# The decay sums of block 1's scan as two products of rounded parts, spread by DVE and GpSimd

## The chip, the cores and the metric

The kernel runs on one core of a Trainium2 chip. The metric is the time of one execution on the device in microseconds (us), lower is better. The inputs are drawn at random with a fixed seed, the weights lie in HBM, and everything is computed in one launch.

## The reference

A transformer of one block of a first kind and two layers of a second, on 512 tokens of width 1024. The change lies in the state-space branch (SSD) of the first block, which works in chunks of 128 tokens with 16 heads of 64:

```python
def ssd_scan(x, dt, A, Bm, Cm):
    ...
    a = (dt * A).reshape(b, c, l, h).transpose(0, 3, 1, 2)
    a_cs = jnp.cumsum(a, axis=-1)
    ...
    seg = a_cs[..., :, None] - a_cs[..., None, :]
    Lmat = jnp.exp(jnp.where(causal, seg, -jnp.inf)).reshape(b, g, e, c, l, l)
    cb = jnp.einsum("bclgn,bcsgn->bcgls", Cc, Bc)
    y_diag = jnp.einsum("bcgls,bgecls,bcsgep->bclgep", cb, Lmat, xc)
    decay = jnp.exp(a_cs[..., -1:] - a_cs).reshape(b, g, e, c, l)
    states = jnp.einsum("bclgn,bgecl,bclgep->bcgepn", Bc, decay, xc)
    ...
```

What is summed here is `seg`: for each head and each pair of tokens (t, s) of a chunk, the sum of the decays `a` over the tokens from s + 1 to t.

## The kernel before

Almost all products are large: a weight chunk of 128 columns times the 512 tokens. Each is made as three products of rounded parts: weights and activations are split into a high part, rounded to the type fp32r, and a low part, the rest, and high times high, high times low and low times high are added up in PSUM (`product`, L784, and `product_thirds`, L796). The weights arrive by DMA from SP's queue in four slots; ScalarE (ACT) makes the high part (`high_at`, L729), DVE the low part (`low_at`, L734) and in later parts of the kernel GpSimd every second one (`low_pool`, L765). In block 1 GpSimd has nothing to compute up to the feed-forward part.

The scan of block 1 is interleaved by hand with such products. `ssd_steps` (L263) is the one list of steps from which the order of PE, the order of the PSUM banks and the marks for ACT and DVE are made: `fill(n)` puts n times 8 products of the convolution input and of the first merge (L796, L1027) between two steps. There are 16 steps n, four for each chunk c of 128 tokens, four heads each. From step 9 on there is one `fill` in a step and no longer two.

A step's path is this. `spread(n)` on DVE (L2147) writes `ta`, 128 tokens by 4 heads times 128 columns: the decay `avec` of each token and head, times the triangle `le`. `seg(n)` on PE (L2064) multiplies the triangle `gt` by it, in f32: this is the sum of decays for every pair of tokens. ACT takes the exponential (L2129, `dec`), DVE multiplies by `cbm` (L2229), which is the product of B and C with the causal mask. Every second step `pair` follows on PE: the diagonal part (L2073), the part from the state before (L2080) and the new state (L2087). On DVE the pair is finished by L2167, L2170 (`yoff`, `ytok`), L2180 and L2183 (`prev`). Each engine works through its own list in order. On DVE the low part of a weight chunk, the additions of the merge (L1091) and the turned-back output (L2196) stand between the steps. `ta` has two buffers, so `spread(n)` waits until `seg(n - 2)` is closed.

Ahead of the scan stands the end of the attention. DVE calculates `dt` and `avec` in small operations (`dt_end_dve`, L1952 to L1962), then combines the three attention groups: PE spreads the weights of the groups (`alpha`, L1592) and DVE multiplies and adds (L1833, L1836); ACT and DVE round the sum into `baH` (L1719) and `baL` (L1840). PE can spread the next weights only when DVE has freed a bank.

`st.s` gives an instruction a semaphore step and `st.w` makes the engine wait for its own steps; `M(name)` is a group of products in one of four PSUM banks, and `misc_ready` counts the closed ones.

Of the kernel before, what the change touches and what calls it, by code (L numbers as in the profile page):

```python
# [18 lines left out]
F32 = mybir.dt.float32  # L19
F32R = mybir.dt.float32r  # L20
ALU = mybir.AluOpType
# [4 lines left out]
P = 128  # L26
S = 512
# [235 lines left out]
def ssd_steps(bturn, xturn, decay, seg, pair, yturn, fill):  # L263

    bturn(0)
    fill(2)
    bturn(1)
    fill(3)
    for c in range(4):
        xturn(c)  # L270
        fill(1)
    for n in range(18):
        if n < 16:
            if n % 4 == 0:
                decay(n // 4)
            seg(n)
        fill(1)
        if n >= 2 and n % 2 == 0:
            pair((n - 2) // 4, (n - 2) % 4 // 2)
        if n >= 5 and n % 4 == 1:  # L280
            yturn((n - 5) // 4)
        fill(1 if n < 9 else 0)
# [270 lines left out]
def by_pool(x):  # L553
    return x in BESIDE or x >= FIRST and x % 2 == 1
# [7 lines left out]
def orders(l):  # L562
    return ORDERS[0 if l is None else l + 1]
# [37 lines left out]
def build(nc, a, out, consts, attn_consts, ropes, dists, line_dram):  # L601
# [4 lines left out]
    def at(name, shape, dt, off):  # L606
        return nc.alloc_sbuf_tensor_at(name, shape, dt, offset=off)
# [42 lines left out]
    def C(name, rows=P):  # L650
        o, n = CN[name]
        return cn[0:rows, o:o + n]
# [4 lines left out]
    def sem(name):  # L657
        if name not in sems:
            sems[name] = nc.alloc_semaphore(name)
        return sems[name]  # L660

    gemm_ready, misc_ready = sem("gemm_ready"), sem("misc_ready")
# [32 lines left out]
    def M(*name, l=None, i=0, n=0):  # L695
        return Grp(orders(l)[2], "m", *name, i=i, n=n)
# [61 lines left out]
    def low_pool(e, name, l):  # L758

        x = orders(l)[0].names[name]  # L760
        if not by_pool(x):
            return
        slot, n = x % SLOTS, orders(l)[0].sizes[x - orders(l)[0].base]
        e.wait_ge(hi_ready, x + 1)
        e.tensor_tensor(wL[:, slot, 0:n], wR[:, slot, 0:n], wH[:, slot, 0:n].bitcast(F32), ALU.subtract).then_inc(sem("lo_pool"), 1)  # L765
# [641 lines left out]
    def kb(name, shape, off, dt=F32):  # L1407

        return at(name, shape, dt, F0 + int(off * 1024))
# [3 lines left out]
    vt = [kb("vt0", [P, NT, GW], 42), kb("vt1", [P, NT, GW], 48)]  # L1413
# [36 lines left out]
    def bias_pool(e, g):  # L1450

        for h in range(HG):
            base = line_dram[HG * g + h]
            src = bass.AP(tensor=base.tensor, offset=base.offset + 127, ap=[[LINE - 1, P], [1, 256]])
            e.dma_start(biasT[g % 2][:, h, :], src).then_inc(sem(f"bias_in{g}"), 16)
# [10 lines left out]
    def block1_pool(e):  # L1466
        for name in ORDERS[0][0].names:
            if name == ("qkv", 2, 2):
                e.wait_ge(sem("line_out2"), 32)
                e.wait_ge(sem("bias_used"), 1)  # L1470
                bias_pool(e, 2)
            low_pool(e, name, None)

    def vtok_pe(pe, g):
# [373 lines left out]
    avec = kb("avec", [P, 4, 16], 111.5)  # L1848
# [2 lines left out]
    xdt = kb("xdt", [P, 4, D], 42)  # L1851
    btok = kb("btok", [P, 4, 256], 58)
    dec = kb("dec", [P, 4, S], 70)
    ta = kb("ta", [P, 2, S], 78)
    xdd = kb("xdd", [P, S], 82)
    prev = kb("prev", [P, D], 88)
    ytok = kb("ytok", [P, D], 92)
# [89 lines left out]
    def dt_end_dve(st):  # L1947
        e = st.e
        v, av, u, um, ln, dt = (dts[:, x] for x in range(6))
        e.wait_ge(sem("edt_ready"), 2)  # L1950
        st.w()
        st.s(e.tensor_tensor(ln, ln, dt, ALU.add))  # L1952
        st.w()
        st.s(e.tensor_tensor(ln, ln, um, ALU.mult))
        st.w()
        st.s(e.tensor_tensor(ln, ln, av, ALU.mult))
        st.s(e.tensor_scalar(v, v, 0.0, None, ALU.max))
        st.w()
        st.s(e.tensor_tensor(dt, ln, v, ALU.add))
        st.s(e.tensor_scalar(dtb[:, 1, :], dtb[:, 1, :], -1.0, None, ALU.mult))  # L1960
        st.w()
        st.s(e.tensor_tensor(avec[:, :, :], dt, dtb[:, 1:2, :].broadcast_to([P, 4, 16]), ALU.mult))  # L1962
        st.w()
        e.sem_inc(sem("a_ready"), 1)

# [62 lines left out]
    def ssd_pe(pe, fill):  # L2028
        def bturn(x):
            pe.wait_ge(sem("xc_ready"), x + 1)  # L2030
            g = M("bt", x)
            o = g.open(pe)
            for c in range(4):
                ins = pe.transpose(o[:, c * P:(c + 1) * P], xB[:, x, c * P:(c + 1) * P], C("ident"))
            g.close(ins)

        def xturn(c):
            pe.wait_ge(sem("xc_ready"), 12)
            for x in range(2):
                g = M("xt", c, x)  # L2040
                o = g.open(pe)
                for m in range(4):
                    ins = pe.transpose(o[:, m * P:(m + 1) * P], (xc03, xc47)[x][:, m, c * P:(c + 1) * P], C("ident"))
                g.close(ins)

        def decay(c):
            pe.wait_ge(sem("a_ready"), 1)
            g = M("ac", c)
            o = g.open(pe)
            for x, name in enumerate(("gt", "le", "ones")):  # L2050
                ins = pe.matmul(o[:, 16 * x:16 * x + 16], C(name), avec[:, c, :], start=True, stop=True)
            g.close(ins)
            g = M("cb", c)
            o = g.open(pe)
            for x in range(2):
                ins = pe.matmul(o[:, x * P:(x + 1) * P], xB[:, x, c * P:(c + 1) * P], xC[:, x, c * P:(c + 1) * P],
                                start=True, stop=True)
            g.close(ins)

        def seg(n):  # L2060
            pe.wait_ge(sem("ta_ready"), n + 1)
            g = M("seg", n)
            o = g.open(pe)
            g.close(pe.matmul(o[:, :], C("gt"), ta[:, n % 2, :], start=True, stop=True))  # L2064

        def pair(c, x):
            n = 4 * c + 2 * x
            g = M("yd", c, x)
            o = g.open(pe)
            for r in range(2):  # L2070
                pe.wait_ge(sem("m_ready"), n + r + 1)
                for h in range(4):
                    ins = pe.matmul(o[:, (4 * r + h) * HD:(4 * r + h + 1) * HD], dec[:, (n + r) % 4, h * P:(h + 1) * P],  # L2073
                                    xdt[:, c, (8 * x + 4 * r + h) * HD:(8 * x + 4 * r + h + 1) * HD], start=True, stop=True)
            g.close(ins)
            if c > 0:
                pe.wait_ge(sem("prev_ready"), 2 * c)
                g = M("yo", c, x)
                o = g.open(pe)
                g.close(pe.matmul(o[:, :], xC[:, x, c * P:(c + 1) * P], prev[:, x * S:(x + 1) * S], start=True, stop=True))  # L2080
            if c < 3:
                if c == 0 and x == 0:
                    pe.wait_ge(sem("btok_ready"), 1)
                pe.wait_ge(sem("xdd_ready"), 2 * c + x + 1)
                g = M("st", c, x)
                o = g.open(pe)
                g.close(pe.matmul(o[:, :], btok[:, c, x * P:(x + 1) * P], xdd[:, :], start=True, stop=True))  # L2087

        def yturn(c):
            pe.wait_ge(sem("ytok_ready"), 2 * c + 2)  # L2090
            for x in range(2):
                g = M("yT", c, x)
                o = g.open(pe)
                for m in range(4):
                    ins = pe.transpose(o[:, m * P:(m + 1) * P], ytok[:, (4 * x + m) * P:(4 * x + m + 1) * P], C("ident"))
                g.close(ins)
        ssd_steps(bturn, xturn, decay, seg, pair, yturn, fill)

    def ssd_act(st, follow):
# [12 lines left out]
        for n in range(16):  # L2112
# [21 lines left out]
            if n < 4:  # L2134
                for m in (2 * n, 2 * n + 1):
                    st.f(e.activation(xc(m), xc(m), ACT.Copy, scale=PT[:, 3, 32 + m:33 + m]), sem("xs_ready"), 12 + m + 1)

    def ssd_dve(st, follow):
        e = st.e
        dt = dts[:, 5]  # L2140

        def spread(n):
            c, q = n // 4, n % 4
            if n >= 2:
                e.wait_ge(misc_ready, M("seg", n - 2).nth)
            st.w()
            st.s(e.tensor_tensor(ta[:, n % 2, :].rearrange("p (h t) -> p h t", h=4),  # L2147
                                 C("le").unsqueeze(1).broadcast_to([P, 4, P]),
                                 avec[:, c, 4 * q:4 * q + 4].unsqueeze(2).broadcast_to([P, 4, P]), ALU.mult))
            st.w()  # L2150
            e.sem_inc(sem("ta_ready"), 1)

# [47 lines left out]
        for c in range(4):  # L2200
            follow("xt", c)
            for x in range(2):
                g = M("xt", c, x)
                o = g.take(e)
# [4 lines left out]
        for n in range(18):  # L2209
            c, q = n // 4, n % 4  # L2210
            if n < 16 and q == 0:
                g = M("cb", c)
                o = g.take(e)
# [3 lines left out]
            if n + 1 < 16:  # L2217
                spread(n + 1)
# [1547 lines left out]
```

## Time and profile before

| | |
|---|---|
| median of 3 runs | 3039.8 us |
| lowest and highest run | 3037.8 and 3041.1 us |
| the profiled execution | 3036.9 us |
| its span, first to last instruction | 3034.9 us |
| its mean granted clock of TensorE | 0.995 |
| PE busy | 2967.6 us (98%) |
| DVE busy | 1538.6 us (51%) |
| ACT busy | 1280.4 us (42%) |
| GpSimd (POOL) busy | 425.1 us (14%) |

The profile names engines PE (products), PEld (weight loads), DVE, ACT, POOL and SP. Records of products overlap: each is listed with its whole passage through the array, so what one costs in a stream is the distance of the starts, and an f32 product of 128x512 has two records. A timeline row gives start, duration, engine, line, what is written and read, and in brackets how long the engine sat idle before it and what ended that. The scan of block 1 lies at 332 to 442 us.

### The profile page before, as it was taken

The page shows a single profiled execution, that of the slowest core. Times are in us where ns is not written, and L with a number is a line of the kernel's source. Part 1 is how long each engine was busy: PE and PEld are TensorE (multiplying, and loading weights), DVE is VectorE, ACT ScalarE, POOL GpSimd, SP SyncE. Part 2 cuts the span into 40 slices and gives each one's busy share as a digit, 9 for nine tenths or more (in the row PEclk, how much of TensorE's full clock was granted, in tenths as well). Part 3 has the DMA queues.
Part 4 walks back from the last instruction along what each step waited for, and adds up shares of the span by engine and source line. Part 5 has one row for each costly group of instructions (what it writes and reads, how often), then busy time and mean ns, then how long its engine had stood idle before and what let it go on. Part 6 is the DMA issues. An engine that isn't in the chain of part 4 may idle for free. (4 is left out here: it accounts for less than half of the span.)

```text
span 3034.9 us, 36225 instructions
## 1 busy us (share of the span) xinstructions
PE 2967.6 (98%) x13356; PEld 2326.5 (77%) x13356; DVE 1538.6 (51%) x2050; ACT 1280.4 (42%) x1887; POOL 425.1 (14%) x246
## 2 busy tenths in 40 slices
PE   7999999999999999999999999999899999999999
PEld 6876778888778776677777888887667777888887
DVE  3437767445764666655534551435654634453241
ACT  3556325333533455655534432234555544342221
POOL 5000000000100001211111222221211111222221
PEclk9999999999999999999999999999999999999999
DMA  7322113333323332122322333333112322333332
GB/s 188 85 67 70 52 47 97 98 97 98 102 84 106 88 99 64 49 71 80 102 63 90 92 97 97 97 97 97 54 52 84 98 78 70 97 97 97 97 97 91
DMA packets 464324, 264.20 MB, mean 87 GB/s; under 512 B 21291, under 2 KB 453261, under 8 KB 464177
## 3 DMA queue, kind: packets, MB, share of 16 engines
q1 hardware_dynamic: 458224, 251.14, 28.8%
q0 software_dynamic: 5952, 11.13, 1.4%
q8 instruction: 88, 1.44, 0.2%
q14 instruction: 60, 0.48, 0.1%
HBM read 254.85 MB, written 5.64 MB: 86 GB/s over the span
## 5 line engine op out<-in xcount | busy, mean ns | idle before, releaser
L765 POOL TENSOR_TENSOR wL<-wR,wH 128x1024 fp32r<-128x1024 f32 (+1 forms) x157 | 378.4, 2411 | 2490.5 <-ACT wH L729 2490.5
L729 ACT ACTIVATE wH<-wR 128x1024 fp32r<-128x1024 f32 (+1 forms) x476 | 491.4, 1032 | 423.2 <-DMA wR<-in_w_mlp_out_dram 196.9
L734 DVE TENSOR_TENSOR wL<-wR,wH 128x1024 fp32r<-128x1024 f32 (+3 forms) x319 | 378.5, 1187 | 382.2 <-ACT wH L729 351.6
L796 PE MATMUL ps<-uH,wH 128*128 128x512 f32 x1176 | 479.4, 408 | 6.5 <-DVE wL L734 6.0
L796 PE MATMUL ps<-uL,wH 128*128 128x512 f32 x1176 | 476.1, 405 | 0.0
L796 PE MATMUL ps<-uH,wL 128*128 128x512 f32 x1176 | 473.3, 402 | 0.0
L784 PE MATMUL ps<-uH,wH 128*128 128x512 f32 x976 | 385.5, 395 | 3.9 <-DVE wL L734 2.8
L784 PE MATMUL ps<-uL,wH 128*128 128x512 f32 x976 | 380.6, 390 | 0.0
L784 PE MATMUL ps<-uH,wL 128*128 128x512 f32 x976 | 380.4, 390 | 0.0
L796 PEld LDWEIGHTS ps<-uH,wH 128*128 128x128 f32 x1176 | 223.1, 190 | 75.4 <-issue 20.4
L784 PE MATMUL ps<-mH,wH 128*128 128x512 f32 x688 | 268.1, 390 | 2.1 <-DVE wL L734 2.1
L796 PEld LDWEIGHTS ps<-uL,wH 128*128 128x128 f32 x1176 | 223.2, 190 | 60.6 <-issue 17.7
L796 PEld LDWEIGHTS ps<-uH,wL 128*128 128x128 f32 x1176 | 222.9, 190 | 60.6 <-issue 16.3
L784 PE MATMUL ps<-mH,wL 128*128 128x512 f32 x688 | 267.7, 389 | 0.0
L784 PE MATMUL ps<-mL,wH 128*128 128x512 f32 x688 | 267.6, 389 | 0.0
L784 PEld LDWEIGHTS ps<-uH,wH 128*128 128x128 f32 x976 | 183.4, 188 | 51.6 <-DVE wL L734 8.5
L784 PEld LDWEIGHTS ps<-uL,wH 128*128 128x128 f32 x976 | 183.7, 188 | 38.9 <-issue 1.4
L784 PEld LDWEIGHTS ps<-uH,wL 128*128 128x128 f32 x976 | 183.6, 188 | 38.4
L784 PEld LDWEIGHTS ps<-mH,wH 128*128 128x128 f32 x688 | 129.1, 188 | 29.7 <-DVE wL L734 2.9
L784 PEld LDWEIGHTS ps<-mL,wH 128*128 128x128 f32 x688 | 129.2, 188 | 26.7
L784 PEld LDWEIGHTS ps<-mH,wL 128*128 128x128 f32 x688 | 129.1, 188 | 26.7
L3548 ACT ACTIVATE mH<-msc 128x512 f32 x64 | 40.5, 632 | 235.6 <-DVEq L3592 235.6
(471 smaller groups left out, 4221.1 us busy)
## 6 DMA issues: line engine op xcount, KB each, us to landing
wR<-in_w_in_dram SPq DMA_DIRECT2D x185, 512.0 KB, 3.8
wR<-in_w_mlp_in_dram SPq DMA_DIRECT2D x64, 512.0 KB, 4.0
wR<-in_w_mlp_out_dram SPq DMA_DIRECT2D x64, 512.0 KB, 4.0
wR<-in_ffn_w_up_dram SPq DMA_DIRECT2D x44, 512.0 KB, 3.8
wR<-in_w_branch_dram SPq DMA_DIRECT2D x24, 512.0 KB, 3.4
wR<-in_w_out_dram SPq DMA_DIRECT2D x16, 512.0 KB, 4.1
wR<-in_ffn_w_down_dram SPq DMA_DIRECT2D x16, 384.0 KB, 3.3
wR<-in_ffn_w_down_dram SPq DMA_DIRECT2D x16, 320.0 KB, 3.1
```

What stands on the lines that cost most here:

```text
L729: st.f(st.e.activation(wH[:, slot, 0:n], wR[:, slot, 0:n], ACT.Copy), hi_ready, c + 1)
L734: st.f(st.e.tensor_tensor(wL[:, slot, 0:n], wR[:, slot, 0:n], wH[:, slot, 0:n].bitcast(F32), ALU.subtract), lo_ready, c + 1 if done is Non ...
L765: e.tensor_tensor(wL[:, slot, 0:n], wR[:, slot, 0:n], wH[:, slot, 0:n].bitcast(F32), ALU.subtract).then_inc(sem("lo_pool"), 1)
L784: ins = pe.matmul(outp, w[:, k, c0:c0 + m], x[:, k0 + k, :], start=k0 == 0 and s == 0, stop=k0 + kt == kn and s == len(steps) - 1)
L796: ins = pe.matmul(o[:, :], w[:, k, :], x[:, k, :], start=s == 0, stop=s == 3 * KD - 1)
L3548: st.f(e.activation(mHf[:, ds((4 * i + j) * S, S)], msc[:, j % 2, :], ACT.Copy), sem("hidH_ready"), x + 1)
```

## The change

The decays are split into a high part `avH`, rounded to fp32r, and the rest `avL` (three more operations on DVE behind `avec`, with the triangle `gt` copied as fp32r into `gtR`). DVE's `spread` works from `avH`. GpSimd makes `tl` from `avL` in the same way, 16 operations of 128x512 with two buffers. `seg` becomes two products of fp32r parts into the same bank, the second behind a wait for `tl`. Each `tl` waits for the close of `seg(n - 2)`. DVE also waits for the last `vt` transpose ahead of the copy, because `tl` and the new small tiles lie where `vT` was.

```diff
 def block1_pool(e):
+            if name == ("z", 0):
+                ssd_pool(e)
...
-    ta = kb("ta", [P, 2, S], 78)
+    ta, tl = kb("ta", [P, 2, S], 78, F32R), kb("tl", [P, 2, S], 104, F32R)
+    gtR = kb("gtR", [P, P], 108, F32R)
+    avH, avL = kb("avH", [P, 4, 16], 108.5, F32R), kb("avL", [P, 4, 16], 108.75, F32R)
...
         st.s(e.tensor_tensor(avec[:, :, :], dt, dtb[:, 1:2, :].broadcast_to([P, 4, 16]), ALU.mult))
+        e.wait_ge(misc_ready, M("vt", 3).nth)
+        st.s(e.tensor_copy(gtR[:, :], C("gt")))
+        st.w()
+        st.s(e.tensor_copy(avH[:, :, :], avec[:, :, :]))
+        st.w()
+        st.s(e.tensor_tensor(avL[:, :, :], avec[:, :, :], avH[:, :, :].bitcast(F32), ALU.subtract))
         st.w()
         e.sem_inc(sem("a_ready"), 1)
...
             g = M("seg", n)
             o = g.open(pe)
-            g.close(pe.matmul(o[:, :], C("gt"), ta[:, n % 2, :], start=True, stop=True))
+            pe.matmul(o[:, :], gtR[:, :], ta[:, n % 2, :], start=True, stop=False)
+            pe.wait_ge(sem("tl_ready"), n + 1)
+            g.close(pe.matmul(o[:, :], gtR[:, :], tl[:, n % 2, :], start=False, stop=True))
...
+    def ssd_pool(e):
+
+        e.wait_ge(sem("a_ready"), 1)
+        for n in range(16):
+            c, q = n // 4, n % 4
+            if n >= 2:
+                e.wait_ge(misc_ready, M("seg", n - 2).nth)
+            e.tensor_tensor(tl[:, n % 2, :].rearrange("p (h t) -> p h t", h=4), C("le").unsqueeze(1).broadcast_to([P, 4, P]),
+                            avL[:, c, 4 * q:4 * q + 4].bitcast(F32).unsqueeze(2).broadcast_to([P, 4, P]),
+                            ALU.mult).then_inc(sem("tl_ready"), 1)
...
             st.s(e.tensor_tensor(ta[:, n % 2, :].rearrange("p (h t) -> p h t", h=4),
                                  C("le").unsqueeze(1).broadcast_to([P, 4, P]),
-                                 avec[:, c, 4 * q:4 * q + 4].unsqueeze(2).broadcast_to([P, 4, P]), ALU.mult))
+                                 avH[:, c, 4 * q:4 * q + 4].bitcast(F32).unsqueeze(2).broadcast_to([P, 4, P]), ALU.mult))
```

## Rows read from the trace of the kernel before

**Rows 1.** The page: busy us, share of the span, instructions of TensorE.
```profile
PE 2967.6 (98%) x13356; PEld 2326.5 (77%) x13356; DVE 1538.6 (51%) x2050; ACT 1280.4 (42%) x1887; POOL 425.1 (14%) x246
```

**Rows 2.** Windows: length, busy by engine (instructions), granted clock, DMA share, GB/s.
```profile
340.00:400.00 60.00, 60.00 (x291) 45.82 (x290) 38.57 (x54) 21.07 (x32) 0.00 (x0) 1.00 0.19 52
400.00:426.00 26.00, 22.10 (x110) 15.93 (x108) 19.37 (x29) 4.35 (x7) 0.00 (x0) 1.00 0.12 34
426.20:429.40 3.20, 3.20 (x7) 1.79 (x7) 2.41 (x4) 0.60 (x1) 0.00 (x0) 0.50 0.00 0
```

**Rows 3.** Waits of PE, 400 to 442 us: total us, times, longest.
```profile
PE ps L2064 <- DVEq L2151: 2.7, 3, 1.9
PE ps L2073 <- DVEq L2231: 1.5, 2, 1.2
```

**Rows 4.** Waits of PE, 300 to 340 us.
```profile
PE ps L1592 <- DVE mg L1833: 3.0, 2, 1.8
```

**Rows 5.** Tile view of ta: count, ns min/median/max, first and last start.
```profile
L2064 PE MATMUL ps<-ta,cn x32: 590/592/1061, 344.2 to 433.4; 128*128 128x512 f32 x32
L2147 DVE TENSOR_TENSOR ta<-cn,avec x16: 691/692/695, 332.5 to 428.2; 128x512 f32<-128x512 f32 x16
```

**Rows 6.** Timeline of PE around step 1: start us, duration us.
```profile
348.52 0.39 PE L796 MATMUL ps<-uH,wH 128*128 128x512 f32 x1
348.75 1.02 PE L2064 MATMUL ps<-ta,cn 128*128 128x512 f32 x2
349.20 0.80 PE L796 MATMUL ps<-uL,wH 128*128 128x512 f32 x1
349.84 0.40 PE L796 MATMUL ps<-uH,wL 128*128 128x512 f32 x1
```

**Rows 7.** Timeline of DVE, 385 to 427 us.
```profile
388.31 0.69 DVE L2147 TENSOR_TENSOR ta<-cn,avec 128x512 f32<-128x512 f32 x1
...
395.77 0.69 DVE L2167 TENSOR_TENSOR yoff<-ps,ex 128x512 f32<-128x512 f32 x1 [3.65 <-PE ps L2080]
...
398.99 1.23 DVE L734 TENSOR_TENSOR wL<-wR,wH 128x1024 fp32r<-128x1024 f32 x1 [0.24 <-DVE prev L2183]
...
403.39 0.96 DVE L734 TENSOR_TENSOR wL<-wR,wH 128x768 fp32r<-128x768 f32 x1
...
410.75 0.69 DVE L2180 TENSOR_TENSOR prev<-prev,ex 128x512 f32<-128x512 f32 x1
...
419.70 0.69 DVE L2167 TENSOR_TENSOR yoff<-ps,ex 128x512 f32<-128x512 f32 x1 [2.75 <-PE ps L2080]
...
421.26 0.69 DVE L2180 TENSOR_TENSOR prev<-prev,ex 128x512 f32<-128x512 f32 x1
```

**Rows 8.** Timeline of PE, 385 to 431 us.
```profile
390.58 1.02 PE L2064 MATMUL ps<-ta,cn 128*128 128x512 f32 x2
...
407.02 1.10 PE L2073 MATMUL ps<-xdt,dec 128*128 128x64 f32 x8 [1.25 <-DVEq L2231]
...
425.90 1.88 PE L2064 MATMUL ps<-ta,cn 128*128 128x512 f32 x2 [1.90 <-DVEq L2151]
```

**Rows 9.** Timeline of DVE behind avec, 305 to 312 us.
```profile
307.19 0.22 DVE L1962 TENSOR_TENSOR avec<-dts,dtb 128x64 f32<-128x64 f32 x1
307.63 1.88 DVE L1833 TENSOR_TENSOR mg<-mg,ps 128x512 f32<-128x512 f32 x3 [0.22 <-DVE avec L1962]
309.66 1.42 DVE L1836 TENSOR_TENSOR mg<-mg 128x512 f32<-128x512 f32 x2
```

**Rows 10.** Timeline of GpSimd, 1188.8 to 1195 us.
```profile
1188.92 5.22 POOL L765 TENSOR_TENSOR wL<-wR,wH 128x1024 fp32r<-128x1024 f32 x2 [7.65 <-ACT wH L729]
```

**Rows 11.** Timeline of DVE in the same stretch.
```profile
1189.18 0.69 DVE L2870 TENSOR_TENSOR raw<-ps,cs_g 128x512 f32<-128x512 f32 x1
...
1191.99 2.69 DVE L2881 TENSOR_TENSOR qk_g<-qk_g,rs 128x512 f32<-128x512 f32 x1
```

**Rows 12.** Groups by shape on GpSimd: busy us, mean ns, idle before, releaser.
```profile
L765 POOL TENSOR_TENSOR wL<-wR,wH 128x1024 fp32r<-128x1024 f32 x155 | 375.8, 2425 | 2472.7 <-ACT wH L729 2472.7
...
L765 POOL TENSOR_TENSOR wL<-wR,wH 128x512 fp32r<-128x512 f32 x2 | 2.6, 1285 | 17.7 <-ACT wH L729 17.7
```

## The prediction

> **What bounds the kernel now.** I read the engines' shares first: PE is busy 98% of the span [rows 1], so a change counts by what it takes from PE or makes PE wait. Next the stages in time: from 340 to 400 us PE is busy 60.00 of 60.00 us, GpSimd (POOL) 0.00. From 400 to 426 us PE is busy only 22.10 of 26, DVE 19.37, and from 426.2 to 429.4 us the granted clock is 0.50, the 1.2 GHz level [rows 2]. Then who makes PE wait: in 400 to 442 us the scan's own steps on DVE, the spread of the decays (2.7 us, three times) and the masking of the decays (1.5 us) [rows 3], and in 300 to 340 us the combination of the attention outputs on DVE, 3.0 us [rows 4]. So the scan has two parts. Up to about 396 us PE sets the pace and saved PE time is time. After that the bound goes back and forth: PE waits for a DVE chain, and DVE for a PE product.
>
> **The product itself.** The f32 sum is two passes per step, 32 records for 16 steps [rows 5]. Their durations overlap the next product, so I take starts: a product of rounded parts starts at 348.52, the f32 sum at 348.75, the next two products at 349.20 and 349.84 [rows 6]. A rounded product costs 348.75 - 348.52 = 0.23 us. From 348.75 to 349.84 lie the sum and one rounded product: 1.09 - 0.23 = 0.86 us for the sum. The change puts two rounded products there, 0.46 us: 0.40 us less a step. All 16 steps would give 6.4 us. No row shows a rounded product with ta or gt as operand; the bounds are 0.46 us (the 128x512 rounded rows) and 0.86 us (no gain over f32). I take 0.46, the nearest row in shape and in type. The second product's wait for tl is met early: tl of step n may begin when step n - 2 has closed, two steps (over 8 us) ahead.
>
> **Which savings arrive.** Steps 0 to 8 lie ahead of the product that DVE waits 3.65 us for, and starts on at 395.77 [rows 7], and PE has no idle in them: 9 x 0.40 = 3.6 us. After it, DVE works with hardly a break through the spread for step 10 (PE waits 0.5 us for it) and on to the masking that releases the second half of the pair at 407.02, where PE waits 1.25 us [rows 7, 8]. PE arrives earlier at both and waits longer: the savings of steps 9 and 10 are lost. The same holds from the next product that DVE waits for to step 12, at about 414 us (step 11 lost), and from 419.70 to step 14 at 425.90 (step 13 lost), and behind 433 us (step 15). Step 12 comes through, since DVE waits 2.75 us for PE at 419.70: 0.40 us. Step 14 comes through too; it runs at the 0.50 clock, where the saving is up to twice that, 0.8 us. Gains: 3.6 + 1.2 = 4.8 us.
>
> **The front.** Behind avec DVE gets three more operations and their waits, and the first multiplication of the attention combination stands behind them; PE waits for that one. Neighbours: the 128x64 operation of avec takes 0.22 us [rows 9]. With a wait ahead of each I put 0.26 us for one of that size; the copy of gt has no wait to avec and overlaps part of it, 0.15: 0.15 + 0.26 + 0.26 = 0.67 us later. The two small ones are bounded by 0.22 and by the 0.44 us from avec's start to the first multiplication. The copy is 128x128 and shows in no row; 0.15 (hidden) to 0.69 us (a 128x512 spread [rows 5]) bound it, the small rows are nearest. The new wait in DVE's queue, for the fourth vt transpose, costs nothing: PE's order has it in attention step 6 of 10, and avec stands behind step 10. Nothing new is issued on SP or by DMA.
>
> **What GpSimd does to DVE.** At 1188.92 GpSimd begins two subtractions, 5.22 us in all [rows 10]. Beside them a DVE operation that reads PSUM and one SBUF tile takes its 0.69 us, but one with two SBUF inputs takes 2.69 us instead of 0.69 and ends 0.54 us behind GpSimd's end (1191.99 + 2.69 = 1194.68 against 1194.14) [rows 11]. So a two-SBUF-input DVE operation does not run beside a GpSimd one. The Trainium skill, "SBUF — State Buffer", section "SBUF: two separate sides", says the shared port pair is an exclusive lock that whoever starts first holds for the whole instruction; this trace agrees (2.69 us instead of 0.69). By that rule this change is not free on idle GpSimd, and the sum is the one below; without it it would be that of the second case.
> Price of one tl: a 128x512 GpSimd operation takes 1.285 us, a 128x1024 one 2.425 [rows 12]. None has broadcast inputs; bounds 1.285 and 2.425, and I take 1.285, the same shape.
> A tl runs from just behind the close of step n - 2, about 0.6 us after its start. What DVE has there:
> - tl 0 and 1 at about 308.2 to 310.8. DVE's multiplications read PSUM and pass; the first addition [rows 9], then at 310.33, waits to 310.8 and ends some 0.3 us late. Front in all: 0.67 + 0.3 = 1.0 us, passed on to PE's second wait for the combination (3.0 - 1.8 = 1.2 us [rows 4], at 318).
> - tl 2 to 10 in 345 to 392 us: they can delay spreads and maskings by up to 1.2 us. DVE is busy 38.57 of the 60 us there [rows 2], and it waits 3.65 us at their end. The tightest is step 8: its spread runs 388.31 to 389.0 [rows 7], PE takes it at 390.58 [rows 8], 1.6 us later. tl 9, from about 386.1 us, holds the low conversion ahead of that spread up for 1.2 us; with the 0.40 us that PE is earlier nothing is left. I count 0.1 us.
> - tl 11 at 398.4 to 399.7 stops the low conversion of 398.99: +0.6. tl 12 at 403.3 to 404.6 stops the one of 403.39 (both moved by 0.6): +0.4.
> - tl 13 and tl 15 stop the multiplication of prev (410.75 and 421.26): +0.8 and +0.9. tl 14 stops only xdd, ahead of the 2.75 us idle: nothing [rows 7].
> Tail: 0.6 + 0.4 + 0.8 + 0.9 = 2.7 us, all on DVE chains for which PE waits.
>
> **The clock.** PE idle of 1.90 us went ahead of the stretch at 0.50 [rows 2, 8]; the 1.25 us at 407.02 had none behind it (the whole of 400 to 426 us is at 1.00). That idle becomes 1.25 + 0.40 + 0.4 = 2.1 us. I expect one more such stretch there. The existing one, over 3.2 us of half clock, costs half of that, 1.6 us, where PE sets the pace. Behind 407 PE sets it only up to the DVE restart, and then has 1.5 us of slack: I take 1.0 us. Bounds 0 and 3.2 us (none, or two in full).
>
> **Sum.** -4.8 + 1.0 + 0.1 + 2.7 + 1.0 = 0.0 us. The profiled execution took 3036.9 us with its span of 3034.9 us, 2.9 us below the median of the runs, 3039.8; the same step on the median gives 3039.8.
>
> **Rivals.**
> 1. DVE isn't held up (GpSimd's operations fall beside idle or PSUM work): -4.8 + 0.7 = -4.1, 3035.7 us. For it: DVE reads PSUM in half of its scan steps. Against it: the four places are named above, and tl follows step n - 2 at a fixed distance. 0.13.
> 2. PE sets the pace throughout: -6.4 + 0.7 = -5.7, and if the stretch at half clock at 426 goes too, 1.6 more, -7.3: 3032.5 us. Against it: PE's 4.2 us of waits for DVE [rows 3]. 0.05.
> 3. Slower, by one mechanism: GpSimd pays for the broadcast inputs, 2.4 us and not 1.3 a tl. Each of the four collisions costs 1.1 us more (+4.6), the front 2.0 more (tl 0 and 1 then cover both additions and the conversion behind them), the steps before 396 us about 1.2, since their slack is used up, and a second stretch at half clock 1.6: +9.4, 3049.2 us. It decides from about 1.9 us a tl. For it: nothing shows such inputs on GpSimd. 0.14.
> 4. The change doesn't do what it says: the rounded pair takes as long as the f32 sum (0.86 us a step), because the wait between its products exposes the second weight load. Then 4.8 of gains go: +4.8, 3044.6 us. 0.06.
>
> **How the numbers follow.** The forecast, 3039.8 us, has 0.62. A measurement of this kernel can tell some 0.2%, 6 us, from no change. Faster by more than that needs the end of rival 2: 0.04. Slower by more than that is rival 3, and a little of rival 4 with more clock lost: 0.15. Within it: 0.81. The range leaves out most of rivals 2 and 3: 3034.5 (rival 1 and 1 us of scatter) to 3047.0 us (forecast with the clock's upper bound and rival 4, or rival 3 at 2 us a tl).
>
> **What would show it.** The sum's line in the tile view of ta should have 16 rounded products and 16 of tl, starts 0.23 us apart. 16 GpSimd rows of near 1.3 us with the product's name tl; DVE's low conversions near 399 and 404 and the prev multiplications near 411 and 422 at 1.2 to 1.8 us instead of 0.69 to 1.23; the first combination 0.67 us later behind avec; PE's waits in the tail 4.2 + about 4 us. If PE's waits for DVE in 400 to 442 us don't grow, rival 1 or 2 holds. If a tl takes over 1.9 us, rival 3. If the starts of the rounded pair lie over 0.4 us apart, rival 4. A new wait for tl on PE would make the whole account wrong.

## The result, and the profile after

The changed kernel takes 3034.74 us in the median of 20 executions (3029.19 to 3036.35), the kernel before 3038.84 us (3035.41 to 3041.34, also 20): ratio 0.9983, with a 95% interval of 0.9977 to 0.999. That is 4.1 us less by the medians, outside the measurement's scatter, where I had forecast no change. (The forecast of 3039.8 us also stood on a median of before that was 1.0 us higher than the one measured here.) The profiled execution took 3034.45 us; its page answers to [rows 1]:

```profile
span 3032.4 us, 36244 instructions
PE 2960.2 (98%) x13356; PEld 2325.7 (77%) x13356; DVE 1541.2 (51%) x2053; ACT 1281.0 (42%) x1887; POOL 444.3 (15%) x262
```

PE lost 7.4 us of busy time with the same count of matmul records, yet the span is only 2.5 us shorter. POOL has 16 instructions and 19 us more, DVE three instructions more. The windows that answer to [rows 2] (length, busy by engine, granted clock, DMA share, GB/s; the third is 426 to 430 here):

```profile
340.00:400.00 60.00, 59.40 (x314) 48.77 (x312) 45.40 (x57) 21.93 (x33) 12.79 (x10) 1.00 0.22 63
400.00:426.00 26.00, 19.26 (x99) 15.05 (x100) 20.79 (x27) 4.36 (x7) 4.16 (x4) 0.99 0.08 21
426.00:430.00 4.00, 4.00 (x14) 3.20 (x14) 2.38 (x4) 0.77 (x2) 0.00 (x0) 0.62 0.00 0
```

The scan shows its two parts. Up to 400 us PE is still nearly full, and GpSimd now works 12.79 us there. From 400 to 426 us PE is busy 19.26 us where it was 22.10: it waits more. Its waits in 400 to 442 us (total, times, longest), against [rows 3]:

```profile
PE ps L2075 <- DVEq L2175: 5.4, 3, 2.9
PE ps L2086 <- DVEq L2255: 2.6, 2, 2.0
PE ps L2108 <- DVEq L2196: 0.3, 1, 0.3
```

8.0 us for the spread and the masking, where [rows 3] had 2.7 + 1.5 = 4.2. (Three of the four further profiles of the changed kernel have 5.5: 2.9 and 2.6.) The new product and the new operation in the tile view of tl (ns min/median/max):

```profile
L2158 POOL TENSOR_TENSOR tl<-cn,avL x16: 1030/1040/2127, 307.9 to 420.1; 128x512 fp32r<-128x512 f32 x16
...
L2077 PE MATMUL ps<-tl,gtR x16: 389/393/628, 346.6 to 432.5; 128*128 128x512 f32 x16
```

The line of ta (L2075) has 16 records too, where [rows 5] had 32. A tl takes 1.04 us, not the 1.285 that I took from [rows 12]. In step 1 the rounded products start 0.23 us apart (PE's timeline, against [rows 6]):

```profile
350.51 0.39 PE L2075 MATMUL ps<-ta,gtR 128*128 128x512 f32 x1
350.74 0.39 PE L2077 MATMUL ps<-tl,gtR 128*128 128x512 f32 x1
```

**Front.** DVE's timeline behind avec, against [rows 9]:

```profile
306.93 0.23 DVE L1967 TENSOR_TENSOR avec<-dts,dtb 128x64 f32<-128x64 f32 x1
307.07 0.22 DVE L1969 CAST gtR<-cn 128x128 fp32r<-128x128 f32 x1
307.33 0.20 DVE L1971 CAST avH<-avec 128x64 fp32r<-128x64 f32 x1
307.56 0.22 DVE L1973 TENSOR_TENSOR avL<-avec,avH 128x64 fp32r<-128x64 f32 x1
308.00 1.88 DVE L1835 TENSOR_TENSOR mg<-mg,ps 128x512 f32<-128x512 f32 x3 [0.22 <-DVE avL L1973]
310.03 1.42 DVE L1838 TENSOR_TENSOR mg<-mg 128x512 f32<-128x512 f32 x2
```

From avec to the first multiplication it is 308.00 - 306.93 = 1.07 us, before 0.44: +0.63. The first addition starts 2.03 us behind that multiplication, as it did in [rows 9]: tl 0 and 1 don't stop it.

**Tail.** DVE's timeline at the four places, against [rows 7], and GpSimd's at the first and third (the other two start at 401.48 and 420.14):

```profile
394.13 0.69 DVE L2191 TENSOR_TENSOR yoff<-ps,ex 128x512 f32<-128x512 f32 x1 [2.13 <-PE ps L2093]
...
397.34 1.56 DVE L734 TENSOR_TENSOR wL<-wR,wH 128x1024 fp32r<-128x1024 f32 x1 [0.24 <-DVE prev L2207]
...
402.07 1.25 DVE L734 TENSOR_TENSOR wL<-wR,wH 128x768 fp32r<-128x768 f32 x1
...
409.73 1.29 DVE L2204 TENSOR_TENSOR prev<-prev,ex 128x512 f32<-128x512 f32 x1
...
420.44 1.29 DVE L2204 TENSOR_TENSOR prev<-prev,ex 128x512 f32<-128x512 f32 x1
```
```profile
396.78 1.04 POOL L2158 TENSOR_TENSOR tl<-cn,avL 128x512 fp32r<-128x512 f32 x1 [5.34 <-PE ps L2077]
...
409.44 1.04 POOL L2158 TENSOR_TENSOR tl<-cn,avL 128x512 fp32r<-128x512 f32 x1 [6.92 <-PE ps L2077]
```

At each of the four, GpSimd started 0.3 to 0.6 us ahead, and DVE's operation is longer: 1.56 for 1.23, 1.25 for 0.96, 1.29 for 0.69 twice. That is 0.33 + 0.29 + 0.60 + 0.60 = 1.8 us; I had 2.7. Not every execution has all four. In three of the five profiles of the changed kernel taken in all, a stretch at the lower clock lies near 406 us; there tl starts behind the first of the two `prev` (409.75 against 408.85 us in one), which keeps its 0.69 us, and three collisions are left, 1.2 us.

**By stages.** One profile of each kernel doesn't settle 4 us, since the stretches at the lower clock lie in other places from execution to execution. So I took four profiles of the kernel before and five of the changed one (those above and the ones of the experiments). Each stage runs from the start of one row to the start of another: avec, PE's first product with ta, DVE's yoff, and PE's last turned output (L2095 before, L2108 now); means, us:

| stage | before | changed | difference |
|---|---|---|---|
| avec to the first decay product | 37.2 | 37.9 | +0.7 |
| first decay product to yoff of the second pair (395.77 before, 394.13 here) | 51.55 | 47.82 | -3.7 |
| from there to the last turned output | 45.3 | 45.9 | +0.5 |
| behind the scan | 2594.2 | 2590.6 | -3.6 |

The sum is -6.0 before rounding; the means of all executions, 3038.6 us (108) and 3032.8 us (44), differ by 5.8. The first three stages together give -2.5. The rest comes from a stage in which the change has no instruction.

Only the second row is tight (51.54 to 51.56 and 47.82 to 47.83 us). The others move with the stretches at the lower clock: the first from 36.1 to 38.7 and 36.6 to 39.4 us, the third from 44.1 (the one profile of before that has no such stretch in it) to 45.75, and from 45.3 to 46.7 us.

### The profile page after: what moved, and what is told of

Its sections match the earlier page's. It is cut to its first block and busy times, and to the rows that moved or that the text cites. A ratio compares the mean times of both kernels' runs of the same rounds, so it can differ in the third digit from the quotient of the medians.

```text
span 3032.4 us, 36244 instructions
## 1 busy us (share of the span) xinstructions
PE 2960.2 (98%) x13356; PEld 2325.7 (77%) x13356; DVE 1541.2 (51%) x2053; ACT 1281.0 (42%) x1887; POOL 444.3 (15%) x262
## 5 line engine op out<-in xcount | busy, mean ns | idle before, releaser
L784 PEld LDWEIGHTS ps<-uL,wH 128*128 128x128 f32 x976 | 183.3, 188 | 38.7 <-issue 1.4
L784 PEld LDWEIGHTS ps<-uH,wL 128*128 128x128 f32 x976 | 183.2, 188 | 38.7
```

Of the source, the lines that this page charges most:

```text
L784: ins = pe.matmul(outp, w[:, k, c0:c0 + m], x[:, k0 + k, :], start=k0 == 0 and s == 0, stop=k0 + kt == kn and s == len(steps) - 1)
```

## The experiments

Ratios are to the kernel before on the same chip, intervals 95%.

**What GpSimd's work costs in the tail.** Three runs on one chip: the changed kernel again; tl made for two steps only; and the f32 product with GpSimd's work beside it.

> The changed kernel once more, beside the others on this chip. Both theories: about 4 us below the kernel before (ratio 0.9987, give or take 0.0007). What it is for is the trace: if the two slow-clock stretches of double length in the front (309.7 to 316.5 and 319.9 to 326.7 us) come from the longer PE wait ahead of them, they are there again; if they are chance, they are single or at other places.

```diff
-        for n in range(16):
+        for n in range(2):
...
-            pe.wait_ge(sem("tl_ready"), n + 1)
+            if n < 2:
+                pe.wait_ge(sem("tl_ready"), n + 1)
```

> GpSimd makes tl only for steps 0 and 1 and the later steps read these two tiles again, so the low parts of steps 2 to 15 are wrong; both products and all of DVE's work stay. Theory A (DVE operations with two SBUF inputs are held up by GpSimd's): the four long ones of the tail (the conversions 1.56 and 1.25 us, prev 1.29 us twice) go back to 1.23, 0.96 and 0.69 us, and the time falls by the sum of the excess, 1.8 us, against the changed kernel. Theory B (that time is hidden, since PE's wait would have been taken by something else): those operations get shorter, the time stays within 0.5 us.

```diff
-            pe.matmul(o[:, :], gtR[:, :], ta[:, n % 2, :], start=True, stop=False)
             pe.wait_ge(sem("tl_ready"), n + 1)
-            g.close(pe.matmul(o[:, :], gtR[:, :], tl[:, n % 2, :], start=False, stop=True))
+            g.close(pe.matmul(o[:, :], C("gt"), ta[:, n % 2, :], start=True, stop=True))
```

> The front's three operations and all 16 tl of GpSimd, but the sum of decays stays one f32 product as before (tl is waited for and not used). Theory A: slower than before by 0.6 us of front and about 1.8 us of collisions, together +2.4 us. Theory B: +0.6 us. The rounded pair is worth the difference to the changed kernel: 4.8 us by the steps that come through, 6.4 us if all 16 do.

Again: 3030.34 us, 0.9979 (0.997 to 0.9988). The faster time repeats on another chip. Two tl only: 3030.78, 0.998 (0.9971 to 0.9989). The executions don't show the expected 1.8 us; intervals of 0.9 thousandths to each side, 2.7 us, can't tell it from nothing. In the trace it is what was expected (DVE's timeline):

```profile
394.69 1.23 DVE L734 TENSOR_TENSOR wL<-wR,wH 128x1024 fp32r<-128x1024 f32 x1 [0.25 <-DVE prev L2206]
...
399.08 0.96 DVE L734 TENSOR_TENSOR wL<-wR,wH 128x768 fp32r<-128x768 f32 x1
...
406.44 0.69 DVE L2203 TENSOR_TENSOR prev<-prev,ex 128x512 f32<-128x512 f32 x1
...
416.57 0.69 DVE L2203 TENSOR_TENSOR prev<-prev,ex 128x512 f32<-128x512 f32 x1
```

All four have their old durations, and the tail is 44.91 us long against 46.67 in the profile above with its lower-clock stretch in the same step: 1.76 us, nearly the 1.8 of the four.

With the f32 product: 3038.57, 1.0004 (0.9995 to 1.0013), and the stage ahead of 396 us is 51.56 us again, though GpSimd works 9.70 us beside it. So the 3.7 us there are the product's, and GpSimd's work of this size costs nothing while PE sets the pace. In the tail this kernel loses more (wL 1.95 and 1.65 us): its tl starts only 0.16 and 0.21 us ahead of them, so DVE waits for nearly the whole of it. It was expected 2.4 us above the kernel before and came out 1.1 above; it has the front's three operations, and so also the saving behind the scan that is shown below.

**Each part alone.** On one chip: the kernel before again (timed), and one profiled execution each of the kernel before with the front's three operations, of the changed kernel with each tl from step 2 on made twice, and of the high product alone, without tl.

> The kernel before, run as if it were changed. Both theories: ratio 1.000 within 0.0008. For the trace: the stretch from the first sum of decays to the second yoff takes 51.56 us again, the three steps between yoff products behind it 13.42, 10.51 and 13.59 us, the last one 1.6 us less if no slow-clock stretch falls into it. Where the slow-clock stretches of one period lie, and how many there are, differs from the first profile, if theory C holds (their number is chance within one kernel and moves single executions by 1.7 us each).

```diff
+        e.wait_ge(misc_ready, M("vt", 3).nth)
+        st.s(e.tensor_copy(gtR[:, :], C("gt")))
...
+        st.s(e.tensor_tensor(avL[:, :, :], avec[:, :, :], avH[:, :, :].bitcast(F32), ALU.subtract))
```

> The kernel before with the front's three operations alone: f32 sum, no GpSimd work. Theory A: 1.07 us from avec to the first multiplication instead of 0.44, that is +0.63 us; the stretch of the first nine steps 51.56 us and the steps between yoff products 13.42 and 10.51 us as before. Theory B says the same; it is the control for e3.

```diff
+            if n >= 2:
+                e.tensor_tensor(tx[:, n % 2, :].rearrange("p (h t) -> p h t", h=4), C("le").unsqueeze(1).broadcast_to([P, 4, P]),
+                                avL[:, c, 4 * q:4 * q + 4].bitcast(F32).unsqueeze(2).broadcast_to([P, 4, P]), ALU.mult)
             e.tensor_tensor(tl[:, n % 2, :]
```

> From step 2 on GpSimd makes each low part twice, first into a scratch tile that nobody reads, so it holds DVE up for 2.1 us and not 1.0 at every step. This is rival 3 of the prediction at its price. Theory A: each of the four collisions of the tail costs 1.05 us more, so the stretch from the second yoff to the last turned output grows by some 4 us against the changed kernel's 46.67 us, and the first nine steps stay at 47.82 us or lose up to 2 us. Theory B: under 1 us in all.

```diff
-            pe.matmul(o[:, :], gtR[:, :], ta[:, n % 2, :], start=True, stop=False)
-            pe.wait_ge(sem("tl_ready"), n + 1)
-            g.close(pe.matmul(o[:, :], gtR[:, :], tl[:, n % 2, :], start=False, stop=True))
+            g.close(pe.matmul(o[:, :], gtR[:, :], ta[:, n % 2, :], start=True, stop=True))
```

> The rounded high parts alone: one product a step, no tl and no GpSimd work, so the sums lack the low parts. The first nine steps lie on PE: 47.82 - 9 x 0.23 = 45.8 us by both theories. The tail: DVE sets the pace, so only steps 12 and 14 gain, 0.2 us each, against the tail without collisions (44.91 us): 44.5 us.

Before again: 3039.79, 0.9999 (0.9989 to 1.0008). The front alone, 3035.57 in its one execution, was not slower than before; its scan has the stages of before (51.56 and 45.68 us) and 1.07 us from avec to the first multiplication; behind the scan it has 2589.4 us, less than any profile of the kernel before. Part of that is that it has no stretch at the lower clock there, but it was also the first hint that something there depends on DVE's list and not on the products. One product: 45.95 us where two take 47.82, so nine second products cost 1.87 us, 0.21 each. Its tail took 46.09 us where I expected 44.5; it has two stretches at the lower clock in it (400 to 408 and 420 to 428 us, 0.79 each), so it can't be compared. The doubled tl gave 48.44 us in that stage (+0.62) and a tail of 48.79 (+2.1 against 46.67), where I expected some 4; and this tail has two lower-clock stretches where the 46.67 has one, so even the 2.1 is not all GpSimd's. GpSimd's and DVE's timelines show why it is not more:

```profile
411.25 1.57 POOL L2160 TENSOR_TENSOR tx<-cn,avL 128x512 fp32r<-128x512 f32 x1 [6.88 <-PE ps L2078]
412.78 1.03 POOL L2162 TENSOR_TENSOR tl<-cn,avL 128x512 fp32r<-128x512 f32 x1
```
```profile
411.23 0.69 DVE L2208 TENSOR_TENSOR prev<-prev,ex 128x512 f32<-128x512 f32 x1
...
412.79 1.57 DVE L2257 TENSOR_TENSOR dec<-dec,cbm 128x512 f32<-128x512 f32 x1
```

DVE began prev 0.02 us ahead of tx: prev kept its 0.69 us, and GpSimd's operation took 1.57 for 1.04. The next pair started the other way round (412.78 on GpSimd, 412.79 on DVE), and DVE paid. The Trainium skill, "SBUF — State Buffer", section "SBUF: two separate sides", describes the shared port as a lock that the first to start keeps for its whole instruction; both orders are in these lines and agree with it.

The rows also give the price: the second operation is longer by what is left of the first when it starts, less about 0.15 us. What was left and what was added: 0.48 and 0.33, 0.45 and 0.29, 0.75 and 0.60, 0.74 and 0.60 us in the tail; 1.02 and 0.88 for dec above; 2.15 and 2.00 in [rows 10, 11]; and the other way round, tx behind prev, 0.67 and 0.53.

**A version without the collisions.** tl gets four buffers, and each of the last ones is made behind a product after which DVE reads PSUM; the front's three operations, with their wait and the signal to GpSimd, move to DVE's list ahead of the first spread.

```diff
-tl = ... kb("tl", [P, 2, S], 104, F32R)
+tl = ... kb("tl", [P, 4, S], 100, F32R)
...
-            if n >= 2:
-                e.wait_ge(misc_ready, M("seg", n - 2).nth)
+            behind = {2: M("xt", 0, 0), 13: M("yo", 2, 0), 14: M("yo", 2, 1), 15: M("seg", 14)}
+            if n in behind:
+                e.wait_ge(misc_ready, behind[n].nth)
+            elif n >= 4:
+                e.wait_ge(misc_ready, M("seg", n - 4).nth)
...
+        e.wait_ge(misc_ready, M("vt", 3).nth)
+        st.w()
+        st.s(e.tensor_copy(gtR[:, :], C("gt")))
...
+        e.sem_inc(sem("a_ready"), 1)
         spread(0)
```

> The changed kernel with both costs removed: the three small operations of the front stand ahead of the first spread, where PE does not wait for DVE, and tl has four buffers, with GpSimd's operations placed beside DVE work that reads PSUM (tl 13 and 14 behind the yoff products of chunk 2, tl 15 behind step 14, the rest in the stretch before 396 us). Theory A: 2.4 us below the changed kernel, DVE's tail operations at 1.23, 0.96 and 0.69 us. Theory B: 0.6 us below it, from the front alone.

> Both costs removed, a second time. Theory A: the stretch from the second yoff to the last turned output 44.9 us against 46.7 or, with its slow stretch elsewhere, 45.3; in front 0.6 us gained; 2.4 us below the changed kernel in the mean of executions with equal clock. Earlier the two could not be told apart by their medians (3031.2 and 3030.3 us), with a mean clock of 0.9945 against 0.9958.

> Only GpSimd's operations placed, the front as changed. Theory A: steps between yoff products of 13.41 and 10.13 us, as with tl for two steps only; 1.8 us below the changed kernel at equal clock. Theory B: no difference over 0.5 us.

> Only the three small operations moved behind the attention combination, GpSimd as changed. The first multiplication follows avec by 0.3 us and not 1.07; 0.6 to 0.8 us gained in front if PE waits there for DVE, nothing if PE's own work is the bound in front. The tail as in the changed kernel: 14.04 and 10.71 us.

> The changed kernel a third time, as the reference for the next three on one chip. By the stages of its traces (3.7 us gained in the first nine steps, 0.6 lost in front, 0.9 lost behind) it should be 2.4 us below the kernel before; by the executions so far 4 to 7 us. Theory C (the rest is the number of slow-clock stretches, chance by execution): the stages again 47.82 us for the nine steps, 14.04 and 10.71 us for the next two where no slow stretch falls in, and a time from 3027 to 3036 us by how many stretches there are. Theory D (something behind the scan has become faster as well): the part behind the last turned output is over 2 us shorter than 2589 us with no slow stretch in it.

First GpSimd's, then DVE's timeline of the first of these kernels:

```profile
407.14 1.04 POOL L2154 TENSOR_TENSOR tl<-cn,avL 128x512 fp32r<-128x512 f32 x1 [16.03 <-PE ps L2086]
```
```profile
407.20 0.69 DVE L2187 TENSOR_TENSOR yoff<-ps,ex 128x512 f32<-128x512 f32 x1 [0.52 <-PE ps L2086]
...
408.76 0.69 DVE L2200 TENSOR_TENSOR prev<-prev,ex 128x512 f32<-128x512 f32 x1
```

tl lies beside yoff, which reads PSUM and isn't delayed, and prev has 0.69 us again. With tl placed the tail is 44.92 and 44.91 us (first and third kernel of this list; the second, with two lower-clock stretches in it, 45.48) for 46.67 in the profile above, and with the front moved the first multiplication starts 0.26 us behind avec instead of 1.07. Yet the executions don't tell these kernels from the change: 3031.23 (0.9982), then on one chip 3032.05 for both parts (0.9978; 0.9968 to 0.9987), 3032.38 for tl alone (0.998), 3033.11 for the front alone (0.9981) and 3032.8 for the change itself (0.9982; 0.9973 to 0.9991). Of the 2.6 us that the rows of the two cures add up to, the executions show 0.75, within their scatter; and the stage from avec to the first decay product, 38.4 us in all three profiles with the front moved, is not shorter than the changed kernel's 36.6 to 39.4. No version that beats the changed kernel is shown.

**Behind the scan.** Four more profiles, two of each kernel, to see what repeats.

> One more profiled execution of the kernel before. Theory C (what the stages don't account for is where the slow-clock stretches fall): nine steps 51.56 us, the two steps behind 13.42 and 10.52 us, a slow stretch near 426 to 430 us again; the part behind the last turned output anywhere from 2589 to 2595 us. Theory D (the parts outside the scan are longer in the kernel before): that part over 2593 us again, as in both profiles so far.

> The same a second time. Theory C: a value from 2589 to 2595 us behind the scan that need not agree with the run before it. Theory D: over 2593 us.

> One more profiled execution of the changed kernel. Theory C: 47.82 us for nine steps; the tail 45.3 us if the slow stretch falls near 405 us and 46.7 us if it falls near 426 us; behind the scan 2589 to 2595 us. Theory D: under 2592 us behind the scan, as in the three profiles so far.

> The same a second time. Theory C: 2589 to 2595 us behind the scan. Theory D: under 2592 us.

Times 3035.92, 3037.24, 3034.34 and 3027.93 us. Behind the scan all four profiles of the kernel before have 2593.4 to 2595.0 us, the five of the changed one 2589.2 to 2591.7. A place that differs in every one of them is in layer 2, near 2157 us. DVE's and GpSimd's timelines, kernel before (the second of these four):

```profile
2157.54 0.69 DVE L2875 TENSOR_TENSOR partner<-partner,cs_d 128x512 f32<-128x512 f32 x1 [0.47 <-DVE qk_d L2899]
2158.26 0.69 DVE L2877 TENSOR_TENSOR qk_d<-qk_d,partner 128x512 f32<-128x512 f32 x1
2159.07 2.89 DVE L2881 TENSOR_TENSOR qk_d<-qk_d,rs 128x512 f32<-128x512 f32 x1
```
```profile
2159.02 2.40 POOL L765 TENSOR_TENSOR wL<-wR,wH 128x1024 fp32r<-128x1024 f32 x1 [10.14 <-ACT wH L729]
```

And the changed kernel (the third):

```profile
2156.04 0.69 DVE L2899 TENSOR_TENSOR partner<-partner,cs_d 128x512 f32<-128x512 f32 x1
2156.77 0.69 DVE L2901 TENSOR_TENSOR qk_d<-qk_d,partner 128x512 f32<-128x512 f32 x1
2157.57 0.69 DVE L2905 TENSOR_TENSOR qk_d<-qk_d,rs 128x512 f32<-128x512 f32 x1
```
```profile
2157.88 2.63 POOL L765 TENSOR_TENSOR wL<-wR,wH 128x1024 fp32r<-128x1024 f32 x1 [10.17 <-ACT wH L729]
```

Before, DVE stands idle for 0.47 us ahead of the partner multiplication. So the multiplication by rs starts 0.05 us behind GpSimd's wL and takes 2.89 us. In the changed kernel the gap isn't there, it starts 0.31 us ahead of GpSimd and takes 0.69. (In the next tile the long operation doesn't go, it only changes: the multiplication by rs, 2.66 us before, or the one ahead of it, 2.76 us in the changed kernel.) PE's waits of the 40 us around it are 3.0 us before and 1.5 us after:

```profile
PE ps L2760 <- ACT gpr L3033: 1.3, 1, 1.3
PE ps L2969 <- DVE bgL L3057: 1.0, 1, 1.0
PE ps L2969 <- ACT gpr L3033: 0.4, 1, 0.4
PE ps L2969 <- ACT gwT L3019: 0.3, 1, 0.3
```
```profile
PE ps L2993 <- DVE bgL L3081: 1.5, 1, 1.5
```

The price shows in PE's distance between the same two products on either side of the place, in the same two profiles:

```profile
2132.79 0.50 PE L796 MATMUL ps<-uH,wH 128*128 128x512 f32 x1 [1.38 <-DVE wL L734]
2192.54 0.50 PE L796 MATMUL ps<-uH,wH 128*128 128x512 f32 x1
```
```profile
2131.65 0.50 PE L796 MATMUL ps<-uH,wH 128*128 128x512 f32 x1 [1.37 <-DVE wL L734]
2189.68 0.50 PE L796 MATMUL ps<-uH,wH 128*128 128x512 f32 x1
```

That is 59.75 us before and 58.03 now, 1.7 us; both have a stretch at the lower clock near 2142 us. The other profiles with one single stretch there have 59.66 and 59.73 before, 58.06 and 58.05 now (one of before has a stretch of double length, 61.16). The two changed ones without a stretch have 56.81 and 56.82: the stretch costs 1.2 us.

Two runs test it from both sides: the kernel before with three unrelated small DVE instructions ahead of its scan, and the changed one with two small ones ahead of just that partner multiplication.

```diff
+        e.wait_ge(misc_ready, M("vt", 3).nth)
+        for _ in range(3):
+            st.w()
+            st.s(e.tensor_copy(dtb[:, 1, :], dtb[:, 1, :]))
+        st.w()
         spread(0)
```

> The kernel before with three more small DVE instructions and their waits ahead of the first spread, where DVE has time; they copy 16 columns onto themselves. Nothing of the change is in it. Theory F (the three more instructions of the change shift DVE's later instruction stream; a gap of 0.47 us that DVE has at 2157 us in all four profiles of the kernel before goes away, and DVE's multiplication by rs then starts ahead of GpSimd's subtraction and not 0.05 us behind it): the multiplication takes 0.69 us instead of 2.89, the part behind the scan takes 2.1 us less at equal slow-clock stretches, and the kernel is about 2.1 us faster than before, with the stages of the scan at 51.56, 13.42 and 10.52 us. Theory C (chance of the slow-clock stretches): 0.47 and 2.89 us as before, no difference.

```diff
             e.wait_ge(sem(f"partner_in{x % 2}"), partner_in(kind, x, l))
             st.w()
+            if kind == "d" and x == 0 and l == 1:
+                for _ in range(2):
+                    st.s(e.tensor_copy(y[:, 0:64], y[:, 0:64]))
+                    st.w()
```

> The changed kernel with two small copies (64 columns onto themselves, 0.2 us each) ahead of the partner's multiplication in the second layer's first tile, which brings back the delay of 0.4 to 0.5 us that the kernel before has there. Theory F: the multiplication by rs starts behind GpSimd's subtraction, takes 2.7 to 2.9 us instead of 0.69, and the kernel is about 2 us slower than the changed one: ratio to the kernel before 0.9988 instead of 0.9982. If the delay alone costs and not the lock, it is 0.4 us at most.

Three more instructions: 3035.48 us against 3038.52 for the kernel before, 0.9991 (0.9982 to 1.0), with the f32 sum and its 51.55 us unchanged. The interval just touches 1; the means (11 and 21 executions) differ by 2.4 us. DVE's timeline has lost the gap and the long operation, PE's waits there are 1.6 us, and the distance between the two products is 57.91 us:

```profile
2159.15 0.69 DVE L2880 TENSOR_TENSOR partner<-partner,cs_d 128x512 f32<-128x512 f32 x1
...
2160.68 0.69 DVE L2886 TENSOR_TENSOR qk_d<-qk_d,rs 128x512 f32<-128x512 f32 x1
```

The changed kernel with the delay, DVE's timeline:

```profile
2150.26 0.42 DVE L2901 COPY qk_d<-qk_d 128x64 f32<-128x64 f32 x2
...
2152.24 2.79 DVE L2909 TENSOR_TENSOR qk_d<-qk_d,rs 128x512 f32<-128x512 f32 x1
```

0.42 us of delay bring the long operation back, and PE's waits with it (3.0 us, the same four rows as before). PE's distance between the two products is 58.56 us, against 56.81 and 56.82 in the changed kernel's profiles that likewise have no lower-clock stretch there: 1.7 us again. Behind the scan it is 2590.80 us against 2589.16 in the last of the four profiles, 1.6 us. Its executions don't tell it apart: 3032.52; 0.9983 (0.9974 to 0.9992), where 0.9988 was expected.

## Why the prediction was wrong

The failed step is the sum. It reads -4.8 + 1.0 + 0.1 + 2.7 + 1.0 = 0.0, has no term for anything behind the scan, where 3.6 us went, and sized its costs too high, the collisions and the clock above all. The product's saving, the front and the collisions that it named are there; the clock's premise is not. Step by step:

- **The product** (0.40 us less a step, nine steps): 3.6 forecast, 3.73 measured. Right.
- **Savings in the tail**: 1.2 forecast, 0.83 measured: 45.75 us before, 44.92 without collisions (tl placed), each with one lower-clock stretch in the same step. By the distances of the yoff rows, the stretch with step 12 gave 0.38 us and the one with step 14 gave 0.44, the others nothing: the right steps, but step 14 was put at 0.8. The waits of [rows 3] grew from 4.2 to 8.0 us as foreseen.
- **The front**: 0.67 forecast for the three operations, 0.63 measured on DVE. It reaches PE: of the two profiles with the most alike lower-clock stretches there, PE waits 0.42 us before and 1.04 now, and the stage is 36.08 and 36.62 us. The 0.3 us for the first addition didn't come: at 1.04 us each, tl 0 and 1 were done at 309.96, and the addition starts at 310.03. The middle's 0.1 didn't come either.
- **Collisions**: the four places were right, the size was not: 2.7 forecast, 1.8 measured. The mis-sized term is tl's duration, 1.285 for 1.04: four times 0.245 is 1.0, close to the difference of 0.9. What counts is how much of tl is left when DVE comes; in three of five profiles it is nothing at the third place. Rival 3's direction, that broadcast inputs cost GpSimd more, was wrong: its operation is shorter than the contiguous row.
- **The clock**: 1.0 us forecast for one more stretch near 407. It came in three of the five profiles, but in those the one at 426 was gone, so the net is nothing or a gain. Its premise, that an idle of PE brings such a stretch, doesn't hold by itself: in one of the four profiles of the kernel before PE waits 1.91 us ahead of the same product (at 425.20 us), and the granted clock of 424 to 434 us is 1.00. Windows of the profile of the first experiment:

```profile
400.00:410.00 10.00, 8.05 (x33) 5.52 (x32) 7.87 (x12) 0.90 (x2) 1.29 (x2) 0.83 0.01 2
...
426.00:430.00 4.00, 4.00 (x25) 3.28 (x24) 1.49 (x3) 1.75 (x2) 0.00 (x0) 1.00 0.42 114
```

- **Behind the scan**: 0 forecast, -3.6 in the means of the profiles. 1.7 us of it is the lock near 2157 us. The remaining 1.9 goes with lower-clock stretches: all four profiles of before have one near 1200 and one at 2142 to 2145 us, and three of them have more besides (one near 796 us, or one of double length); two of the five after have none at either place, and those are the two with the shortest stage. Why these go is open, and nine profiles don't show that the change does it.

So terms too high by 0.9 (collisions), 1.0 (clock) and 0.4 (front and middle), and savings too high by 0.2, turn the forecast 0.0 into about -2.1; the first three stages show -2.5, and what lay outside the sum adds the rest. Rival 1 named the measured difference, -4.1 us, and a time 1.0 us from the measured median. That is luck: its mechanism isn't there, as DVE is held up, at the named places. The lock itself was in my rows [rows 10, 11], as a price for tl. I didn't ask whether the lock's old victims could change sides. Rival 4 is refuted by the starts 0.23 us apart, rival 2 by the waits. The prediction also took 6 us as the least that a measurement can tell; with 20 executions of each kernel the interval is 2 us to either side.

What stays open: why three more instructions in DVE's list take away the 0.47 us gap 1850 us later. It is absent in every profile of a kernel that has them (but for the one where the two copies fill the place) and present in all four without. The version with both cures is 2.6 us better by its rows, and no measurement of the whole kernel shows it.

## What to carry to other kernels

Where two engines share a lock, price a collision by what is left of the holder's operation when the other comes (less 0.15 us here), and place the helper's work behind a product after which the other engine reads PSUM. Look through the whole trace for operations of the same form with two durations (0.69 and 2.89 us here): a start 0.05 us behind the other engine's is a near tie, and an edit far away in that engine's list can turn it. When an edit of a few us is to be judged, take several profiles of each kernel and compare the distance between the same two products, with stretches at the lower clock in the same places, and rerun with the suspected by-product alone; here the kernel before with three idle instructions gave 2.4 of the 5.8 us, by the means.

## What was not expected of the hardware

- A GpSimd multiplication of two broadcast inputs, 128x512, takes 1.04 us, less than the 1.285 us of the subtraction with contiguous inputs [rows 12]. Whether the inputs or the operation make the difference is not shown. The two rows of 1.285 began 0.13 and 0.10 us before a DVE operation with two SBUF inputs ended, within the 0.15 us that cost nothing elsewhere.
- An engine that comes second is held up in either direction: GpSimd's operation takes 1.57 for 1.04 us behind prev, and wL 2.63 for 2.40 us behind the multiplication by rs.
- Three instructions of DVE near 307 us (or 332 us) remove an idle gap of 0.47 us near 2157 us, in every profile taken.
